# An RWKV-7 block and a grid block on one core: the first stage works token tile by token tile

## The diff under test

ACT squares all four tiles and takes the root of each on its own, as it lands; DVE inverts and scales each (the last in two halves); PE turns tile by tile into eight banks that are all open at once, with `out_bank` on banks 1 to 7 and 0. The first-stage calls of `next_bank` go from nine (eight HT blocks and "low") to one ("low"). The low-rank products wait for HT block by block, and for DX only where DX is used. In the mixing loop of DVE and ACT, the mix and its split come one block later behind the difference. The second load of constants is issued behind the four squares.

```diff
@@ TensorE
-            pe.wait_ge(x_scaled, NT)
-            for c in range(KT):
-                o = next_bank(("hT", c))
-                for t in range(NT):
-                    last = nc.tensor.transpose(o[:, t * P:(t + 1) * P], V[:, t, c * P:(c + 1) * P], ident)
-                full(last, ("hT", c))
+            turned_h = [out_bank(("hT", c), (c + 1) % 8) for c in range(KT)]
+            for t in range(NT):
+                pe.wait_ge(x_scaled, t + 1)
+                for c in range(KT):
+                    if t == NT - 1 and c == KT // 2:
+                        pe.wait_ge(x_scaled, NT + 1)
+                    last = nc.tensor.transpose(turned_h[c][:, t * P:(t + 1) * P], V[:, t, c * P:(c + 1) * P], ident)
+                    if t == NT - 1:
+                        full(last, ("hT", c))
             w = weights()
             o = next_bank("low")
-            pe.wait_ge(low_scaled, 2)
             for k in range(KT):
-                pe.wait_ge(dx_ready, k + 1)
                 for wk, x in ((w, HT[:, k, 1:T + 1]), (WMU, DX[:, k, :])):
+                    if wk is w:
+                        stored(pe, ("hT", k))
+                    else:
+                        pe.wait_ge(dx_ready, k + 1)
+                    if wk is WMU and k == 0:
+                        pe.wait_ge(low_scaled, 2)
@@ ScalarE
-            for t in (0, 2):
+            for t in range(NT):
                 act.wait_ge(x_here[t], 16)
-                own.did(A(XI[0][:, 2 * t:2 * t + 2, :], V[:, t, :].rearrange("p (a b) -> p a b", a=2), ACT.Square,
+                own.own(A(XI[0][:, 2 * t:2 * t + 2, :], V[:, t, :].rearrange("p (a b) -> p a b", a=2), ACT.Square,
                           accum_out=ssq[:, t:t + 1]))
+                if t == 0:
+                    act.wait_ge(consts_here, 32)
+                A(rstd[:, t:t + 1], ssq[:, t:t + 1], ACT.Sqrt, bias=eps, scale=1.0 / D).then_inc(x_squared, 1)
             act.dma_start(CON[:, first:], consts[:, first:]).then_inc(consts_rest, 16)
-            act.wait_ge(consts_here, 32)
-            act.wait_ge(x_summed, 2)
-            own.wait()
-            A(rstd, ssq, ACT.Sqrt, bias=eps, scale=1.0 / D).then_inc(x_squared, 1)
-            act.wait_ge(x_rooted, 1)
-            for t in (2, 3):
-                act.wait_ge(x_here[t], 16)
-                A(V[:, t, :], V[:, t, :], ACT.Copy, scale=rstd[:, t:t + 1]).then_inc(x_scaled, 1)
...
-            for c in range(KT + 2):
+            for c in range(KT + 3):
                 if c < KT:
                     copy_h(c)
                 if c == 3:
                     round_weights(0)
-                if c >= 2:
-                    round_mix(2, c - 2)
+                if c >= 3:
+                    round_mix(2, c - 3)
@@ VectorE
-            for t in (1, 3):
-                dve.wait_ge(x_here[t], 16)
-                x2 = V[:, t, :].rearrange("p (a b) -> p a b", a=2)
-                nc.vector.tensor_tensor_reduce(out=XI[1][:, 2 * t:2 * t + 2, :], in0=x2, in1=x2, scale=1.0, scalar=0.0,
-                                               op0=MUL, op1=ADD, accum_out=ssq[:, t:t + 1]).then_inc(x_summed, 1)
...
-            dve.wait_ge(x_squared, 1)
-            nc.vector.reciprocal(rstd, rstd).then_inc(x_rooted, 1)
-            dve.wait_ge(x_rooted, 1)
-            for t in (0, 1):
-                dve.wait_ge(x_here[t], 16)
-                TS(V[:, t, :], V[:, t, :], rstd[:, t:t + 1], None, MUL).then_inc(x_scaled, 1)
+            for t in range(NT):
+                dve.wait_ge(x_squared, t + 1)
+                r = rstd[:, t:t + 1]
+                nc.vector.reciprocal(r, r).then_inc(x_rooted, 1)
+                dve.wait_ge(x_rooted, t + 1)
+                for h in range(1 + t // (NT - 1)):
+                    at = slice(0, D) if t < NT - 1 else slice(512 * h, 512 * h + 512)
+                    TS(V[:, t, at], V[:, t, at], r, None, MUL).then_inc(x_scaled, 1)
...
-            for c in range(KT + 2):
+            for c in range(KT + 3):
                 if c < KT:
                     stored(dve, ("hT", c))
                     TT(DX[:, c, :], HT[:, c, 0:T], HT[:, c, 1:T + 1], SUB).then_inc(dx_ready, 1)
-                if 1 <= c <= KT:
-                    dve.wait_ge(dx_ready, c)
-                    mix(2, c - 1)
-                if c >= 2:
-                    split_mix(2, c - 2)
+                if 2 <= c < KT + 2:
+                    dve.wait_ge(dx_ready, c - 1)
+                    mix(2, c - 2)
+                if c >= 3:
+                    split_mix(2, c - 3)
```

More of the change, by code:

```diff
@@ L351, in rwkv_then_grid_block @@
         k_inverse, k_spread = sem("k_inverse"), sem("k_spread")
-        x_summed, x_rooted, dx_ready, low_scaled = [sem(n) for n in ("x_summed", "x_rooted", "dx_ready", "low_scaled")]
+        x_rooted, dx_ready, low_scaled = [sem(n) for n in ("x_rooted", "dx_ready", "low_scaled")]
         x_squared, x_scaled, mixed = sem("x_squared"), sem("x_scaled"), sem("mixed")
```

## The program it belongs to

```python
def rms_norm(u, g, eps=NORM_EPS):
    u32 = u.astype(jnp.float32)
    y = u32 * lax.rsqrt(jnp.mean(u32 * u32, axis=-1, keepdims=True) + eps)
    return (y * g.astype(jnp.float32)).astype(u.dtype)

def rwkv7_mixer(h, p, v_first):              # h = rms_norm(x, norm_g)
    ...
    dx = token_shift(h) - h
    x_r, x_w, x_k, x_v, x_a, x_g = (h + dx * mu[i] for i in range(6))
    r = x_r @ w_in[:, c[0]:c[1]]
    k = x_k @ w_in[:, c[1]:c[2]]
    v = x_v @ w_in[:, c[2]:c[3]]
    g = jax.nn.silu(x_g @ w_in[:, c[3]:c[4]])
    w_lo = jnp.tanh(x_w @ w_in[:, c[4]:c[5]])      # low-rank, 64 columns
    a_lo = x_a @ w_in[:, c[5]:c[6]]                # low-rank, 64 columns
    ...                                            # scan over the tokens, gate by g, project, add to x
# then a second block (Fourier mixing and neighbourhood attention on a grid), added to x
```

## Baseline

| | before |
|---|---|
| time, median of 3 runs | 774.56 us (774.44 to 777.96) |
| time of the profiled execution | 778.92 us |
| its span | 777.0 us |
| mean granted TensorE clock in it | 0.996 |
| PE busy | 739.1 us (95%) |
| DVE busy | 449.1 us (58%) |
| ACT busy | 306.6 us (39%) |
| POOL busy | 171.7 us (22%) |
| chain that ended last | PE 89%, DVE 4%, issue 2%, DMA 2%, ACT 1% |

### Its profile

The page is one execution under the profiler, slowest core; times in us unless marked ns, Lnnn a source line. Parts: engine busy times, 40 slices in busy tenths (PEclk is TensorE's granted clock), DMA queues, the critical chain, the costliest instruction groups (busy, mean ns, idle before and its releaser), DMA issues.

```text
span 777.0 us, 17629 instructions
## 1 busy us (share of the span) xinstructions
PE 739.1 (95%) x7606; PEld 603.9 (78%) x7606; DVE 449.1 (58%) x801; ACT 306.6 (39%) x644; POOL 171.7 (22%) x132
## 2 busy tenths in 40 slices
PE   3999999999999879988899999999999999999997
PEld 3488888777777667778788888877777777776897
DVE  4853633777899524355854523859655766754711
ACT  5543534566543112343343446433224444434300
POOL 1253431000134222324211000840000000004651
PEclk9999999999999989999999999999999999999999
DMA  8033224223266773560004136122302121133131
GB/s 257 28 91 99 82 82 142 82 83 74 69 149 129 163 227 112 167 219 4 5 3 170 48 109 137 45 82 82 108 22 61 46 64 30 54 96 107 57 109 55
DMA packets 116765, 72.83 MB, mean 94 GB/s; under 512 B 26832, under 2 KB 114128, under 8 KB 116688
## 3 DMA queue, kind: packets, MB, share of 16 engines
q1 hardware_dynamic: 98496, 65.12, 28.8%
q10 hardware_dynamic: 18192, 6.58, 3.4%
HBM read 64.35 MB, written 7.34 MB: 92 GB/s over the span
## 4 chain that ended last, share of the span: by engine, by line
PE 89%; DVE 4%; issue 2%; DMA 2%; ACT 1%; POOLq 0%; POOL 0%; SPq 0%; ACTq 0%; DVEq 0%
PE bank L530 19%; PE bank L999 9%; PE bank L524 8%; PE bank L526 8%; PE bank L525 8%; PE bank L1040 2%; PE bank L1023 2%; PE bank L643 2%; PE bank L692 2%; PE bank L549 2%; PE bank L778 2%; PE bank L675 2%; PE bank L1133 1%; PE bank L1135 1%; PE bank L1134 1%
## 5 line engine op out<-in xcount | busy, mean ns | idle before, releaser
L530 PE MATMUL bank<-arena 128*128 128x256 f32 x736 | 165.0, 381 | 0.0
L530 PEld LDWEIGHTS bank<-arena 128*128 128x128 f32 x736 | 137.9, 190 | 24.9 <-issue 7.0
L2068 POOL TENSOR_TENSOR w_lo<-arena,w_hi 128x1024 fp32r<-128x1024 f32 x24 | 59.7, 2488 | 179.1 <-ACT w_hi L1250 179.1
L1250 ACT ACTIVATE w_hi<-arena 128x1024 fp32r<-128x1024 f32 x44 | 46.4, 1057 | 88.2 <-DMA arena<-w_in 83.6
L524 PE MATMUL bank<-x_hi,w_hi 128*128 128x512 f32 x192 | 76.6, 399 | 0.0
L526 PE MATMUL bank<-x_hi,w_lo 128*128 128x512 f32 x192 | 75.6, 394 | 0.0
L525 PE MATMUL bank<-x_lo,w_hi 128*128 128x512 f32 x192 | 75.3, 392 | 0.0
L2164 POOL COPY arena<-arena 128x512 f32<-128x512 f32 x4 | 2.5, 613 | 185.3 <-DVE arena L1975 185.3
L524 PEld LDWEIGHTS bank<-x_hi,w_hi 128*128 128x128 f32 x192 | 36.1, 188 | 9.0 <-issue 1.2
L526 PEld LDWEIGHTS bank<-x_hi,w_lo 128*128 128x128 f32 x192 | 36.0, 188 | 8.3
L525 PEld LDWEIGHTS bank<-x_lo,w_hi 128*128 128x128 f32 x192 | 36.1, 188 | 7.9
(11 more groups left out here) (268 smaller groups left out, 1624.8 us busy)
## 6 DMA issues: line engine op xcount, KB each, us to landing
arena<-w_in SPq DMA_DIRECT2D x45, 512.0 KB, 4.0
arena<-w_ada SPq DMA_DIRECT2D x12, 1024.0 KB, 5.9
arena<-w_in SPq DMA_DIRECT2D x8, 1024.0 KB, 5.6
arena<-w_out SPq DMA_DIRECT2D x8, 1024.0 KB, 5.2
lt_dram<-arena ACTq DMA_DIRECT2D x16, 256.0 KB, 2.8
arena<-x SPq DMA_DIRECT2D x4, 512.0 KB, 5.7
arena<-x SPq DMA_DIRECT2D x1, 2048.0 KB, 7.6
out<-arena SPq DMA_DIRECT2D x8, 256.0 KB, 3.0
```

The source lines that it names most:

```text
L530: last = mm(o, lhs(k), rhs(k), start=(k == 0), stop=(k == n - 1))
L1250: A(WHI[n % 3][:, :], WR[n % 3][:, 0:1024], ACT.Copy).then_inc(weights_rounded, 1)
L2068: TT(WLO[n % 3][:, :], WR[n % 3][:, 0:1024], WHI[n % 3][:, :].bitcast(f32), SUB)\
```

## Expected

The prediction took PE to set the first stage's end, with DVE's chain and POOL's split limiting the gain. Its terms -4.6 + 5 + 3 - 6 gave about -3 us, so 771.5 us, range 767 to 776.5.

## On the chip

Run time went up by 0.55%.

The kernel before takes 775.2 us (median of 20 runs, 773.21 to 779.27), the changed kernel 779.64 us (median of 20, 773.02 to 781.97): ratio 1.0055, 95% interval 1.0042 to 1.0067, or about 4.3 us slower. The profiled execution of the changed kernel took 777.17 us, the second fastest of its twenty, with a span of 775.3 us; that of the kernel before was one of its slower ones (778.92 us). So the two spans stand the other way round from the medians, and the traces have to be compared stage by stage.

The account below looks back on a forecast made before the run.

Parts of the forecast that it names:

- First stage, 4.6 us won: First stage up to k's second block: it starts near 34.7 instead of 39.3, behind POOL's split; 4.6 us won.
- The wait at `gram(0)`, 5 us lost: Behind g block 5: `gram(0)` waits for two gates, PE idles 8 us, 2.9 at `gram(1)` goes; about 5 us lost.
- 3 us for the clock behind it: Behind the idle stretch at `gram(0)`: idle time may also cost clock; 3 us added.
- The scan hands 6 us back: Scan: starting 5 us later against the w_ada and inverse loads, its 3.40 us wait and slow clock vanish; about 6 us back.
- strongest way to end slower: First stage and scan: slow clock strikes the thinly fed first stage and the scan's wait stays; about 778 us, slower given 0.08.

## Afterwards

### Why the prediction was wrong

The main cause of the measured loss is the bank rotation. The change takes eight calls of `next_bank` out of the first stage; since nothing resets the counter before the end of the first block, every `next_bank` until then hands out a bank two places back, and the g blocks 4 and 5 come to lie on banks 4 and 5. `gram(0)`, a short product right behind g block 5, takes bank 4 by number, and `gram(1)` bank 5. TensorE then waits 5.74 us for the two gates by which DVE empties these banks, and which it reaches only at the end of its triangular solve. With the rotation alone put back in the changed kernel, that wait was gone, g block 5 ended at the same time (246.6 against 246.5 us), the scan started at 260.74 instead of 268.66 us, and the kernel was 0.48% faster than the kernel before (773.05 against 776.96 us, run side by side) instead of 0.55% slower. With the rotation alone moved in the kernel before, it became 1.04% slower (8.1 us, interval 4.6 to 11.6).

Point by point, against a forecast of 771.5 us in a range of 767 to 776.5, where 779.64 us were measured:

- **First stage, 4.6 us won: right in its mechanism, somewhat large.** PE ended its transposes 6.1 us and began k 5.8 us earlier, but DVE's chain of differences, mixes and splits and POOL's split behind it moved far less, and they set the start of the second k block: 34.14 us, with a last wait of 0.40 us for POOL. The trace of the kernel before has that block at 33.83 + 24 x 0.23 = 39.3, so 5.2 us in these two traces. That trace was of an execution that began k late: the kernels with the same first stage and only the rotation moved, or only the w_ada loads cut (the weights of the modulation products, which arrive around the start of the scan), began k at 32.86 and 32.44 instead of 33.83. Times say 3.7 us (ratio 0.9952 with the rotation put back; interval 2.3 to 5.0 us).
- **The wait at `gram(0)`, 5 us lost, and 3 us for the clock behind it: right in mechanism and sum, by luck in two terms.** From the end of the gates to the start of the scan the kernel before needs 266.80 - 258.63 = 8.2 us, and the changed kernel 268.66 - 252.05 = 16.6 us, since `gram(0)` and g block 6 now run behind the gates instead of beside the solve. That is 8.4 us. About 2.9 us of it is clock: with TensorE kept busy during the wait, the same stretch took 13.7 us. The forecast's 3 us for the clock had no working behind it, and its 5 us were 8 us of idle time less 2.9 us of waiting at `gram(1)` that would go away. Both of these came from a trace in which the solve ended late (L643 is `gram`, L675 the first line of the scan):

```profile
259.97 1.10 PE L643 MATMUL bank<-arena 64*64 64x128 f32 x32 [2.85 <-DVE arena L1722]
...
266.80 0.66 PE L675 MATMUL bank<-arena 64*64 64x32 f32 x16
```

The kernel before with only the w_ada loads cut ended the same gates at 256.54 instead of 258.63 us and waited 0.3 us at `gram(1)`, and the changed kernel with the rotation put back waited 0.40. Measured were 5.74 us at `gram(0)` and at most 0.4 us less at `gram(1)`: the first term was 2.3 us and the second 2.5 us too large, and their difference came out right.
- **The scan hands 6 us back: this step failed.** The forecast took the 3.40 us wait at 281.46 us in the kernel before for a collision of the scan with loads that had been issued at their own time, and let it vanish, with its slow clock, once the scan started later. In the code the first w_ada loads wait for g blocks 5 to 7 and the others for the scan's own modulation products, so they largely move with the scan: between the changed kernel with the rotation put back and the changed kernel the scan's start moved by 7.9 us and the issue of the third w_ada load by 5.9 us (265.13 to 271.04). In a second trace of the changed kernel the wait is 3.0 us, the clock behind it 0.50, and the scan 132.4 us, as long as in the kernel before. Only the first trace, one of the fastest executions of the changed kernel, shows a scan of 128.5 us, with a wait of 1.2 us at that line. With the w_ada loads cut to an eighth in both kernels, the wait and the slow clock in the scan go from both traces, and the changed kernel is still slower than the kernel before by a factor of 1.0053: the term was 6 us, and what the runs show is nothing, within some 2 us by the spread of the runs.
- **The sum.** Without that step the forecast's own terms, -4.6 + 5 + 3, give 3.4 us slower, or about 778 us; the measured terms, -3.7 for the first stage and 8.1 for the rotation, give 4.4 us, and the change measured 4.3. About 778 us is also the time which the forecast named for its strongest way to end slower. Half of the reason it gave for that was right, that the scan's wait stays; the other half, a slow clock in the thinly fed first stage, was not: the granted clock was 1.00 up to 40 us.

The wait that was to vanish is real money, though not the change's: with the w_ada loads cut the kernel before takes 767.63 us, 1.1% less. What it most likely is, the trace of the kernel before shows in two places. Line 788 is a small product between the steps of the scan. The first of its four matmul instructions runs at 277.79, the other three at 281.46, and the code has no semaphore between the first and the second; and in that gap, with the queues at 108% of 16 engines, one single 16 KB piece of code arrives. The timeline, then the DMA view of 278 to 281.5 us (queue, kind: packets, MB, share):

```profile
277.79 0.27 PE L788 MATMUL bank<-arena 128*128 128x2 f32 x1
281.46 0.49 PE L788 MATMUL bank<-arena 128*128 128x2 f32 x3 [3.40 <-issue]
```

```profile
q1 hardware_dynamic: 1217, 1.22, 107.9%
q8 instruction: 1, 0.02, 1.9%
```

So TensorE most likely waited for its own next instructions, which came late behind the loads. That the loads cause the wait is shown by cutting them, after which it was 0.3 us; that it is a wait for code is argued and not shown. The Trainium skill (Runtime: NRT & Kernel Launch, Instruction fetch mechanics) says that an engine's code is refilled in 16 KiB blocks and that crossing such a block is "mostly hidden". The size agrees with the 16 KB piece here. If these are waits for code, the hiding fails at this place, with 3.0 to 3.6 us in four traces (1.2 us in a fifth), and the measurement decides.

### What to carry to other kernels

When a change alters how many buffers an early stage draws from a rotating pool, list the places further on where the same pool is also used by fixed number: the rotation is state that crosses stages, and here eight calls fewer cost about 8 us some 220 us later; one line that resets the counter turns a loss of 0.55% into a gain of 0.48%. Before counting on a later start to dodge a burst of transfers, look at what releases those transfers: if it is the stage itself, they come along. Where two terms of a sum are read from one trace, look whether a second execution shows them too: the 2.85 us wait at `gram(1)` was 0.3 us in another. And where the profile of one execution carries the sum, hold it against the spread of the times: one trace here was 3.7 us above its median and the other 2.5 us below.

### What the runs showed of the hardware

- The granted clock fell behind waits in mid-kernel: to 0.50, the lower of its two levels (1.2 of 2.4 GHz), for the 2.8 us behind a wait of 5.74 us and a mean of 0.65 over the next 5 us, and to 0.50 behind one of 3.0 us in the scan. Behind the 2.85 us wait at the second `gram` of the kernel before it stayed at 1.00 (258 to 265 us), and so it did behind the 13.50 us in which the kernel before waited for its scaled tiles (13.5 to 20 us). With TensorE kept busy by idle work during the first of these waits it stayed at 1.00.
- A wait that no semaphore explains, most likely one for code, can cost as much as a wait for data: 3.4 us, and some 9 us of scan (132.4 against 123.3) with the slow clock and all else that the burst of loads brings. Twenty-four harmless matmuls put into an idle stretch gave 2.9 us there, and the scan behind them took 138.9 us instead of 132.4; why is open.
